# A hybrid encoder layer on eight cores: another order of the first rows, finer waits on PSUM banks, and a last tile stored in four parts

## What was changed

In the head, VectorE's first instruction (it waits for four small loads) moves behind the norms; rows 0 and 1 are normed ahead of the loop, and at each value group the drains of transposes come ahead of the norms of rows; V_ORDER, T_AT and ROW_AT have other numbers, and VectorE has its own list of rows. SyncE's loads of tiles 8 to 11 wait for the last quarter of the value weights. Projection 7 of the attention uses PSUM bank 5 and no longer waits for the last product of the recurrence; projection 9 does. Branch a of gate group 1 is computed ahead of the attention's last weighted sum. The output projection starts at 31 of 32 merged tiles, the first up groups wait for single output adds, and the up groups use the four banks shifted by two. At the end VectorE's order of the last adds and scalings changes, and the last tile is scaled and stored in four parts, each with its own semaphore.

```diff
--- before.py
+++ after.py
@@ -238,17 +238,21 @@
 
         if i >= 3:
             return 4 * i + part + 1
-        return 2 * i + part + 1 if part < 2 else 6 + 2 * i + part - 1
-
-
-
-    V_ORDER = ([(i, 0) for i in range(4)] + [(i, 1) for i in range(4)] + [(i, q) for i in (4, 5) for q in (0, 1)] +
+        if part < 2:
+            return 2 * i + part + 1
+        return {(1, 2): 7, (0, 2): 8, (0, 3): 9, (1, 3): 10, (2, 2): 11, (2, 3): 12}[i, part]
+
+
+
+    V_ORDER = ([(0, 0), (1, 0), (2, 0), (0, 1), (1, 1), (3, 0), (2, 1), (3, 1)] + [(i, q) for i in (4, 5) for q in (0, 1)] +
                [(i, 2) for i in range(6)] + [(i, q) for i in (6, 7) for q in (0, 1, 2)] + [(i, 3) for i in range(8)] +
                [(i, q) for i in range(8, 16) for q in range(4)])
 
-    T_AT = (0, 0, 2, 3, 8, 10, 17, 19)
-
-    ROW_AT = (0, 0, 2, 2, 6, 8, 13, 15, 20, 23, 25, 27, 31, 35, 39, 43)
+    T_AT = (0, 0, 2, 3, 6, 9, 15, 18)
+
+
+    ROW_AT = (-1, -1, 0, 0, 3, 5, 12, 14, 19, 21, 24, 26, 29, 32, 36, 40)
+    ROW_AT_D = ROW_AT[:3] + (2,) + ROW_AT[4:]
     V_LAST0 = max(n for n, (i, q) in enumerate(V_ORDER) if q < 2) + 1
 
 
@@ -299,6 +303,8 @@
         m_ssq, m_sd, m_rstd, m_hn, m_tp, m_ea, m_ed = [sem("m_" + c) for c in ("ssq", "sd", "rstd", "hn", "tp", "ea", "ed")]
         u_p, u_r, u_h, y_p, y_d = sem("u_p"), sem("u_r"), sem("u_h"), sem("y_p"), sem("y_d")
         f_w, f_sq2, f_sd2, f_rs2, f_o = sem("f_w"), sem("f_sq2"), sem("f_sd2"), sem("f_rs2"), sem("f_o")
+        l_oa, l_ob = sem("l_oa"), sem("l_ob")
+        out_l = [sem("out_l_%d" % c) for c in range(4)]
         l_p, l_d, l_sq, l_m, l_r = sem("l_p"), sem("l_d"), sem("l_sq"), sem("l_m"), sem("l_r")
         out_s = [sem("out_%s" % c) for c in "abcd"]
 
@@ -347,10 +353,10 @@
                 e.dma_start(out=dst, in_=src).then_inc(c_dma, 16)
 
 
+            e.wait_ge(v_in[3], 16)
             for i in range(8, 12):
                 e.wait_ge(n_xn, i - 3)
                 x_tile(e, i)
-            e.wait_ge(v_in[3], 16)
             for i in range(8, 16):
                 uT, ts = tile_cols(i)
                 e.wait_ge(n_xn, i + 1)
@@ -387,10 +393,14 @@
             for t in range(7):
                 e.wait_ge(f_o, t + 1)
                 e.dma_start(out=out_d[t * 128:(t + 1) * 128, :], in_=ost[t % 4]).then_inc(out_s[t % 4], 16)
-            e.wait_ge(f_o, 9)
-            e.dma_start(out=out_d[896:1024, :], in_=ost[3]).then_inc(out_s[3], 16)
-            for s in out_s:
-                e.wait_ge(s, 32)
+
+            for cg, done, n in ((2, l_ob, 1), (0, l_oa, 1), (3, l_ob, 2), (1, l_oa, 2)):
+                cs = slice(cg * 512, cg * 512 + 512)
+                e.wait_ge(done, n)
+                e.dma_start(out=out_d[896:1024, cs], in_=ost[3][:, cs]).then_inc(out_l[cg], 16)
+            for j in range(4):
+                e.wait_ge(out_s[j], 16 if j == 3 else 32)
+                e.wait_ge(out_l[j], 16)
 
 
         def weight_loads(e, u):
@@ -738,6 +748,8 @@
 
         def at_bank(g):
 
+            if g == 7:
+                return bk[5]
             return bk[g % 3] if g < 6 else bk[6 + g % 2]
 
         def wait_at_drained(e, g):
@@ -750,9 +762,9 @@
                 e.wait_ge((a_th, a_sq, a_sg)[g], 16)
             elif g < 6:
                 wait_at_drained(e, g - 3)
-            elif g == 6:
+            elif g < 8:
                 e.wait_ge(d_T, t_before(16))
-            elif g == 7:
+            elif g == 9:
                 e.wait_ge(d_om, 16)
             else:
                 wait_at_drained(e, g - 2)
@@ -806,6 +818,8 @@
             else:
                 e.wait_ge(a_ln, 16)
                 e.wait_ge(tp_i, 2)
+                if P == 1:
+                    wait_at_drained(e, 7)
             if j % 2 == 0 and qt in (0, 2, 4, 6):
 
                 last = {0: 8 * j + 5, 2: 8 * j + 6, 4: 8 * j + 9, 6: 8 * j + 11}[qt]
@@ -827,6 +841,9 @@
                     pe_at_chain(e, P + 7)
                 elif P < 63:
                     pe_gate(e, (P - 57) // 2, (P - 57) % 2)
+
+            e.wait_ge(l_ya, 16)
+            pe_gate(e, 1, 2)
             pe_weighted(e, 63)
 
         def pe_gate(e, i, part):
@@ -851,9 +868,8 @@
             chain(e, bk[b], [sl[:, k0 + k, :] for k in range(n)], [src[:, k, ts] for k in range(n)], g_p)
 
         def pe_gates(e):
-            e.wait_ge(l_ya, 16)
             for i in range(32):
-                for part in range(2 if i < 3 else 0, 4):
+                for part in range(3 if i == 1 else 2 if i < 3 else 0, 4):
                     if i < 2 and part == 3:
 
                         for k in range(4):
@@ -890,8 +906,11 @@
             ins.then_inc(m_tp, 1)
 
         def pe_out(e):
-            e.wait_ge(gd_m, 32)
+
+            e.wait_ge(gd_m, 31)
             for i in range(32):
+                if i == 4:
+                    e.wait_ge(gd_m, 32)
                 pe_out_group(e, i)
                 if i in (19, 21, 23, 25):
                     pe_hn(e, (i - 19) // 2)
@@ -905,11 +924,12 @@
             if i >= 4:
                 e.wait_ge(u_r, i - 3)
             elif fb == 0:
-                e.wait_ge(o_d, 32)
+
+                e.wait_ge(o_d, (27, 28, 31, 32)[un])
             if fb == 0 and un in (0, 4):
                 e.wait_ge(m_ea, 4 + un)
                 e.wait_ge(m_ed, 4 + un)
-            chain(e, bk[i % 4], [sl[:, k, fi * 128:(fi + 1) * 128] for k in range(16)],
+            chain(e, bk[(i + 2) % 4], [sl[:, k, fi * 128:(fi + 1) * 128] for k in range(16)],
                   [u2T[:, k, half * 512:(half + 1) * 512] for k in range(16)], u_p)
 
         def pe_mlp(e):
@@ -987,7 +1007,8 @@
             for c in range(2):
                 e.wait_ge(wm_p, c + 1)
                 e.activation(out=wmix[:, c * 512:(c + 1) * 512], in_=bk[c], func=AF.Copy).then_inc(wm_a, 1)
-            for n in range(64):
+
+            def rows(n):
                 for i in range(16):
                     if ROW_AT[i] == n:
                         if i < 4:
@@ -997,11 +1018,15 @@
                         else:
                             e.wait_ge(x_last[i % 4], 16 * (i // 4 - 1))
                         act_norm_row(e, i, xts[i % 4], junk0, ssq0, sd0, n_ssq, n_sd)
+
+            rows(-1)
+            for n in range(64):
                 for i in range(8):
                     if T_AT[i] == n:
                         uT, ts = tile_cols(i)
                         e.wait_ge(n_tp, 2 * i + 1)
                         e.activation(out=uT[:, 0:8, ts], in_=bk[6].bitcast(BF16).rearrange("p (a b) -> p a b", b=128), func=AF.Copy).then_inc(n_ea, 1)
+                rows(n)
                 if n % 2 == 0:
                     i, q = V_ORDER[n]
                     e.wait_ge(v_p, n + 1)
@@ -1179,7 +1204,7 @@
             e.wait_ge(u_p, i + 1)
             if i >= 2:
                 e.wait_ge(u_h, i - 1)
-            e.activation(out=rr[i % 2], in_=bk[i % 4], func=AF.Relu).then_inc(u_r, 1)
+            e.activation(out=rr[i % 2], in_=bk[(i + 2) % 4], func=AF.Relu).then_inc(u_r, 1)
 
         def scalar_program(e):
             act_norm(e)
@@ -1220,7 +1245,9 @@
             e.activation(out=sd7[:, 7:8], in_=ssq7[:, 7:8], func=AF.Sqrt, bias=eps_c[:, 0:1], scale=1.0 / 2048.0).then_inc(f_sd2, 1)
             e.wait_ge(f_rs2, 8)
             e.wait_ge(l_m, 4)
-            e.activation(out=ost[3][:, 0:1024], in_=ost[3][:, 0:1024], func=AF.Copy, scale=rstd7[:, 7:8]).then_inc(f_o, 1)
+            for cg in range(2):
+                cs = slice(cg * 512, cg * 512 + 512)
+                e.activation(out=ost[3][:, cs], in_=ost[3][:, cs], func=AF.Copy, scale=rstd7[:, 7:8]).then_inc(l_oa, 1)
 
 
         def dve_norm(e):
@@ -1229,9 +1256,10 @@
                 e.tensor_copy(wmix[:, c * 512:(c + 1) * 512], bk[c]).then_inc(wm_d, 1)
             e.wait_ge(wm_a, 2)
             e.wait_ge(wm_d, 2)
-            for n in range(64):
+
+            def rows(n):
                 for i in range(16):
-                    if ROW_AT[i] == n:
+                    if ROW_AT_D[i] == n:
                         e.wait_ge(n_sd, i + 1)
                         e.reciprocal(rstd0[:, i:i + 1], sd0[:, i:i + 1]).then_inc(n_rstd, 1)
                         e.wait_ge(n_rstd, i + 1)
@@ -1474,9 +1506,9 @@
                                    op1=ALU.mult).then_inc(f_o, 1)
 
         def vector_program(e):
+            dve_norm(e)
             e.wait_ge(c_dma, 64)
             e.tensor_tensor(out=lbw[:, 0:8], in0=lbl[:, 8:16], in1=lbl[:, 0:8], op=ALU.subtract).then_inc(c_dve, 1)
-            dve_norm(e)
             e.wait_ge(c_act, 2)
             e.tensor_scalar(out=lbw, in0=lbw, scalar1=1.0, scalar2=None, op0=ALU.add).then_inc(c_dve, 1)
             e.wait_ge(c_dve, 2)
@@ -1520,26 +1552,43 @@
                 dve_square(e, i)
             e.wait_ge(u_p, 128)
             e.wait_ge(f_w, 16)
-            for t in range(7):
+            for t in range(6):
                 dve_down(e, 112 + t)
                 if t:
                     dve_final(e, t - 1)
-            dve_final(e, 6)
```

(26 more changed lines are left out.)

## What the kernel has to compute

```python
lb = cumsum(softmax(lb_logits, 0), 0)[0]
u = rms_norm(x, norm_mix_w)                     # 2048 columns
hq, hf, hi, hg, aq, ak, av, gates = split(u @ w_in)
f = sigmoid(hf); g = lb + (1 - lb) * f
o = hgrn2_scan(silu(hq) * 128**-0.5, 1 - g, hi, log(g))   # 8 heads, chunks of 64
y_a = rms_norm(o, hg_norm_w) * silu(hg)
y_b = chunk_band_attention(aq, ak, av, rel_bias)          # 16 heads, own chunk + 8 before
gate_a, gate_b = split(sigmoid(gates))
h = x + (gate_a * (y_a @ w_branch_a) + gate_b * (y_b @ w_branch_b)) @ w_out
h = h + square(relu(rms_norm(h, norm_mlp_w) @ w_up)) @ w_down
out = rms_norm(h, norm_final_w)
```

## The kernel as it stood

| what | value |
|---|---|
| time, median of 3 runs | 2048.11 us (2045.4 to 2178.14) |
| the profiled execution: time, and span of its slowest core | 2046.12 us, 2044.6 us |
| spans of the eight cores | 2037.8 to 2044.6 us |
| busy: TensorE, VectorE, ScalarE, GpSimd | 98%, 40%, 24%, 6% |
| 0 to 20 us: TensorE busy, granted clock, DMA share | 8.83 us, 1.00, 0.79 |
| 20 to 40 us | 13.46 us, 0.84, 1.02 |
| 40 to 60 us | 15.46 us, 0.84, 1.00 |
| 60 to 80 us | 18.36 us, 0.98, 0.22 |
| 80 to 100 us | 20.00 us, 1.00, 0.69 |
| 2020 to 2045 us | 11.69 us, 0.78, 0.41 |

### Its profile

The page is one execution under the profiler, slowest core; times in us unless marked ns, Lnnn a source line. Parts: engine busy times, 40 slices in busy tenths (PEclk is TensorE's granted clock), DMA queues, the critical chain, the costliest instruction groups (busy, mean ns, idle before and its releaser), DMA issues.

```text
span 2044.6 us, 29991 instructions; the slowest of 8 cores (2037.8 to 2044.6 us)
## 1 busy us (share of the span) xinstructions
PE 1998.1 (98%) x11728; PEld 1021.3 (50%) x11728; DVE 825.6 (40%) x1018; ACT 488.5 (24%) x759; POOL 120.2 (6%) x228
## 2 busy tenths in 40 slices
PE   6999999999999999999999999999999999999997
PEld 4785454466566444444444444444444444444443
DVE  3435456644343321211224444444444444444426
ACT  4422477744444401111102300000000000000013
POOL 2000033320000000000000000000000000000000
PEclk9999999999999999999999999999999999999998
DMA  9576234433431383434564824444444444444424
GB/s 233 145 159 104 42 64 74 84 74 58 74 68 34 68 212 67 84 71 82 94 144 73 154 42 83 83 83 83 83 83 74 71 70 70 68 72 73 83 42 165
DMA packets 43131, 183.36 MB, mean 90 GB/s; under 512 B 28273, under 2 KB 28273, under 8 KB 29297
## 3 DMA queue, kind: packets, MB, share of 16 engines
q0 software_dynamic: 11664, 144.71, 40.5%
q1 hardware_dynamic: 31330, 36.73, 6.0%
HBM read 303.06 MB, written 8.39 MB: 152 GB/s over the span
## 4 chain that ended last, share of the span: by engine, by line
PE 96%; DVE 1%; issue 1%; DMA 1%; ACT 1%; SPq 0%; DVEq 0%; ACTq 0%; POOL 0%; POOLq 0%
PE ps L336 53%; PE ps L935 19%; PE ps L623 8%; PE ps L558 6%; PE ps L775 4%; PE ps L959 2%; PE ps L816 1%; PE ps L796 1%; DMA hb<-hbias 1%; PE ps L543 0%; PE ps L679 0%; ACT junk L981 0%; DVE xn_b L1242 0%; PE ps L693 0%; PE ps L690 0%
## 5 line engine op out<-in xcount | busy, mean ns | idle before, releaser
L1429 DVE TENSOR_TENSOR hres<-hres,ps 128x2048 f32<-128x2048 f32 x119 | 272.2, 2287 | 245.9 <-PE ps L935 225.4
L336 PE MATMUL ps<-uT_own,wslot_a 128*128 128x512 bf16 x1536 | 345.1, 379 | 4.9 <-DVE f_om_b L1333 2.2
L336 PEld LDWEIGHTS ps<-uT_own,wslot_a 128*128 128x128 bf16 x1536 | 149.3, 98 | 183.2 <-issue 5.6
L336 PE MATMUL ps<-uT_own,wslot_d 128*128 128x512 bf16 x1024 | 230.3, 379 | 0.0
L935 PE MATMUL ps<-wslot_c,hid_a 128*128 128x512 bf16 x896 | 202.5, 379 | 0.0
L935 PE MATMUL ps<-wslot_b,hid_b 128*128 128x512 bf16 x896 | 202.5, 379 | 0.0
L336 PEld LDWEIGHTS ps<-uT_own,wslot_d 128*128 128x128 bf16 x1024 | 100.2, 98 | 120.8
L935 PEld LDWEIGHTS ps<-wslot_b,hid_b 128*128 128x128 bf16 x896 | 87.7, 98 | 105.7
L935 PEld LDWEIGHTS ps<-wslot_c,hid_a 128*128 128x128 bf16 x896 | 87.7, 98 | 105.7
L1182 ACT ACTIVATE rr_a<-ps 128x512 f32<-128x512 f32 x64 | 38.2, 597 | 380.0 <-PE ps L336 380.0
L336 PE MATMUL ps<-uT_own,wslot_b 128*128 128x512 bf16 x576 | 128.7, 379 | 0.0
(11 more groups left out here) (329 smaller groups left out, 2283.3 us busy)
## 6 DMA issues: line engine op xcount, KB each, us to landing
wslot_a<-w_up POOLq DMA_DIRECT2D x8, 2048.0 KB, 25.1
wslot_c<-w_down POOLq DMA_DIRECT2D x8, 2048.0 KB, 16.7
wslot_d<-w_up POOLq DMA_DIRECT2D x8, 2048.0 KB, 25.3
wslot_b<-w_down POOLq DMA_DIRECT2D x8, 2048.0 KB, 16.5
wslot_a<-w_gate POOLq DMA_DIRECT2D x6, 1536.0 KB, 12.9
hres<-xw SPq DMA_DIRECT2D x8, 1024.0 KB, 20.5
wslot_b<-w_gate POOLq DMA_DIRECT2D x5, 1536.0 KB, 12.8
wslot_c<-w_gate POOLq DMA_DIRECT2D x5, 1536.0 KB, 13.3
```

Of the source, the lines that this page charges most:

```text
L336: ins = e.matmul(out, lhsT=lhs[i], rhs=rhs[i], start=i == 0, stop=i == len(lhs) - 1)
L1429: e.tensor_tensor(out=hres[:, t, :], in0=hres[:, t, :], in1=y, op=ALU.add).then_inc(y_d, 1)
```

## On the chip

New time over old: 0.991, so faster.

| kernel | time, median (range) | ratio to the kernel before, 95% interval |
|---|---|---|
| before | 2045.4 to 2048.1 us (undisturbed runs) | 1 |
| changed | 2028.02 us (2027.6 to 2030.09, 4 runs) | 0.991 [0.9887, 0.9934] |

Two of the four runs of the kernel before were lengthened by a die that ran at a lower clock (2178.14 and 2436.35 us), so its median over all four, 2113.12 us, is no measure of the change; the ratio is of undisturbed runs. The change is 0.9% faster, some 18 us.

A forecast was written before the change was run, and what follows sets the result against it. TensorE, busy 98% of the span, was taken to bound the kernel. Head 10 us, middle 5 and tail 3 sum to 18 us off a profiled 2046: 2029 us, range 2019 to 2042.

The forecast's parts named there:

- 2 us for the start of the head: Head: VectorE's wait until 14.00 us for the hbias load is lifted; the first value then waits for its weights, so 2 us.
- 2 us for the clock in the head: Head: the granted clock of 0.84 from 20 to 60 us should rise a little with fewer gaps, 2 us.
- 2.2 us for a PSUM bank: Middle, attention: bank 5 for chain 7 removes the wait for f_om_b, the recurrence's last product, 2.2 us.
- the up groups' banks: Middle, first up groups: new banks counted as nothing, since VectorE holds that chain next.
- 1 us for the last store in four parts: Tail: with the last store in four parts only a quarter is left at the end, 1 us.
- half of 12 us of waits: Head: norms ahead of drains should halve the 12 us of waits behind late norms and transposes, 6 us.
- The doubt about loads: Head: loads fill the DMA engines from 20 to 60 us, so not all of the waits comes back; no separate size.
- The way to a slower end: Head: x and values load late for the new order, value chains stall at half clock; 20 us lost, 2058 us.
- Branch a beside the last step: Middle, attention's last step: branch a fills most of the 2.2 us wait for PT_b, about 1.7 us.
- the start at 31 merged tiles: Middle, output projection: starting at 31 merged tiles saves 1.8 us.
- Moving tile 6's scaling: Tail: tile 6's final scaling, 2.35 us, moves off the front of the last adds into waiting time, about 2 us.

## Afterwards

### Why the prediction was right in the sum and wrong in most of its terms

The prediction was 2029 us, by 10 us from the head (all that comes before the recurrence's first own projection), 5 from the middle and 3 from the tail. Measured were 2028.02 us, and 12.4, 4.4 and 2.1 us by the mean spans of eight cores. That the sum held is luck: errors of both signs met. Five of its nine terms failed: 2 us for the start of the head gave nothing at its end, 2 us for the clock in the head were 4.3, 2.2 us for a PSUM bank gave nothing, the up groups' banks, put at nothing, took part in a gain, and 1 us for the last store in four parts became a loss of 0.6. (The middle's terms of 2.2, 1.7 and 1.8 come to 5.7 and were entered as 5, and 2046 less 18 is 2028.)

**Main cause.** Most of the gain is where the norms of the first rows stand in the programs of ScalarE and VectorE. With these places alone, put into the kernel before, the head took 209.1 us instead of 220.0 and the time was 2035.62 us, ratio 0.995 [0.9931, 0.997]; with the changed kernel and these places alone taken back, the head took 220.7 us. Before, ScalarE stood at the drain of the first value group until 26.34 us and squared row 2 only then, though nothing else held that row; now it squares it when its load lands, at 21.67 us. The prediction named this order. It expected half of 12 us of waits, 6 us, and that was about right: TensorE's waits behind the first value group fell by 7.0 us (12.0 to 5.0 by the mean of eight cores). Up to that group 1.1 us went, and the other 4.3 us of the 12.4 are matmuls that took less time. The prediction's 2 us for the clock, which "should rise a little", is the term that was mis-sized most. On core 5 the gaps of 3.73, 2.04 and 3.04 us were followed by stretches with a granted clock of 0.68 and 0.70 of full speed, and in the changed kernel it keeps 1.00 throughout; with the norms' places alone, which on core 5 leave no gap over 1.1 us behind the first value group, the clock stayed full on seven of eight cores. So the fall of the clock went with these gaps. Not all of it did: on five of eight cores the changed kernel still falls once, to 0.70 to 0.87 from 30 to 40 us.

The other changes in the head (the order of values and transposes, VectorE's first wait, and loads held back) gave the last 1.5 us together. The old order put back alone cost 2.5 us; the loads were not put back alone.

**The start.** The prediction credited 2 us to lifting VectorE's first wait (it stood until 14.00 us for the small loads, and TensorE waited 8.0 us at the start). With that wait put back alone, the first transpose came 2.8 us later, the first value group 1.2 us later and the head's end 0.2 us later, which is no more than lies between two kernels with the same head. TensorE waits for row 2 in either case, whose norm follows its load. This step failed; the wait was long, but the next one behind it takes up its end.

**The doubt about loads.** The prediction said that full DMA engines from 20 to 60 us would keep back part of the gain. They are as full after (shares of 1.00, 1.03 and 1.00 from 20 to 50 us), and TensorE is busy for 7.23 and 7.54 of 10 us from 20 to 40 us on core 5. Two of its waits there, 1.82 and 1.66 us, are for rows whose squares had waited 1.50 and 0.79 us for their loads; from 40 us on it is busy without a gap. The way to a slower end, a head 20 us longer because value groups stall on loads at half clock, did not come.

**Bank 5 for projection 7.** That the new bank "removes the wait for f_om_b, 2.2" failed. (f_om_b is the recurrence's last product.) The attention's second score group stands right behind that projection and the first weighted sum behind it, and they now wait 1.6 us for the first scores to be drained (tmpS_a) and 1.3 for a projection to be drained (Vext_a), where before there were 2.2 and 0.7: 2.9 us either way. VectorE and ScalarE make both drains as long behind the first score group as before (4.4 and 6.4 us), so the wait at the bank was not the last one. On cores whose clock stays full the stage takes 271.5 us with either bank; with the old bank put back alone it took 271.9 us by the mean of eight cores instead of 272.8, and 271.6 before. What differs is on how many cores the clock fell at the attention's start (three, six and one), and other kernels with the new bank lie between 271.8 and 272.5 us, so the 1.2 us that the stage took longer are not shown to be the bank's.

**Branch a beside the last step, the start at 31 merged tiles, the up groups' banks.** From the last scores to the MLP 5.6 us went. The wait for PT_b, the weights of the attention's last step, fell by 1.7 us (2.2 to 0.5) as predicted, and the one for the last merged tile, 1.8 us, went. Not foreseen was the clock again: around the gap of 2.2 us the granted clock from 690 to 740 us was 0.97 on seven of eight cores, and it is 1.00 on all after; those seven took 465.9 us for this stage by their mean and the eighth 464.2. The new banks of the up groups were counted as nothing, "since that chain is held by VectorE next". But the wait of 1.3 us for hres ahead of them went, and 0.3 us came back as a wait for hn_a and on core 5 another 0.3 for ybT (0.3 to 1.5 us on six cores, none on two); the wait that VectorE causes next (uT_own, 1.4 us) did not grow. These steps were not taken back one by one: their shares are read from the waits, and the new banks are not told apart from the finer waits of the same groups.

**Tail.** Moving tile 6's scaling was worth 2.7 us where 2 were predicted (from the last matmul's start to the last scaling 7.9 us before and 5.2 after, the same on all eight cores). The scaling still stands ahead of the last two adds (2011.01 to 2013.36 us on core 5); what went ahead of it are the other two adds and their weighings. The four stores were to bring 1 us and cost 0.6: from the last scaling's start to the end 5.4 us before and 6.0 after, by the mean of eight cores. The step took the time of a store to go with its size and the issue of four to cost nothing. On core 5 the one store was issued 1.2 us behind the scaling's start and took 3.9 us to land; the four are issued one behind the other over 1.80 us, the last of them 2.0 us behind the scaling's start, and it takes 3.6 us to land (by their median 2.9). The Trainium skill, "DMA: Bandwidth & Descriptors", section "Anatomy of one DMA — SWDGE (gpsimd) path", has a fixed part of a transfer beside one that grows with bytes; it states it for transfers issued from GpSimd, and these stores from SyncE agree: a quarter of the bytes took three quarters of the time by the median, though four at once are no clean measure of one. No run has the new order with a single store, so the 0.6 us is read from the traces of before and after.

### What to carry to other kernels

On an engine that runs in order, work that only waits for a load belongs ahead of a drain that waits for TensorE, and a drain that TensorE waits for belongs ahead of a norm that it does not need yet; both together were worth 10.9 us here, and no run parts them. A gap between matmuls can cost more than itself: here gaps of 3.73 and 2.04 us were followed by a group of 3.57 us instead of 1.91, so a prediction should hold a term for slow matmuls beside the one for the gap. A wait that is lifted counts only as far as the next wait on the same path ends earlier too: here the one at the start, 8.0 us long, gave 0.2 us, and one at a bank, of 2.2 us, gave nothing.

### What the hardware showed that was not expected

Whether the clock falls behind a short gap was not settled by the gap. In the head of the changed kernel core 5 waited 1.82 and 0.94 us and took 1.91 us for the next 16 matmuls; with VectorE's first wait put back the same core had the same two gaps there and took 3.52 us for these matmuls. At the attention's start TensorE waits 1.6 and 1.3 us with projection 7 on the new bank, and 2.2 and 0.7 us with the old one. In the profiled executions of all eight kernels the granted clock from 400 to 470 us was below full on 18 of 40 cores with the new bank and on 8 of 24 with the old, which is no clear difference. A core on which it stayed full took 271.5 us for the attention, and one on which it fell mostly 272.4 to 273.2. A single wait of 2.2 us at the attention's last step took the clock from 690 to 740 us to 0.97 on seven of eight cores of the kernel before. So differences of a microsecond between single executions can be the clock alone.

The slowest core of the changed kernel's profiled execution (core 4, 2028.5 us) is 4.4 us above the mean of eight: its second tile of x had landed later than core 5's (16.07 and 12.66 us), it waited 1.5 us for ybT where the others waited 0.4 or less, and its clock at the attention's start fell for longer (0.95 from 400 to 470 us, others 0.98 or 1.00). None of these is in the kernel's program; eight cores load and clock a little differently, and the time is that of the last one.
